# Probability products on normalised tokens in three fp32r terms, with two query-weight chunks loaded at their end

**Profile.** How to read it: one execution, slowest core, us unless ns; L and a number is a source line. 1 busy time by engine, 2 the same in 40 slices (tenths; PEclk the granted TensorE clock), 3 DMA queues, 4 the chain that set the end, 5 groups by cost and what they waited for, 6 DMA issues and landing times.

```text
span 271.9 us, 3662 instructions; the slowest of 8 cores (268.9 to 271.9 us)
## 1 busy us (share of the span) xinstructions
PE 177.1 (65%) x1418; PEld 94.1 (35%) x1418; DVE 125.3 (46%) x318; ACT 60.6 (22%) x143; POOL 54.4 (20%) x63
## 2 busy tenths in 40 slices
PE   0059599989999989999997844234743333333434
PEld 0005366866675975566222332011110000001012
DVE  0442641656365052211362199369944444554472
ACT  1633711284222142111052400021100000000012
POOL 2010400504200100000010057702762327000000
PEclk9999959999999999999999965555555555555557
DMA  6999999999999999999999999999999999999980
GB/s 152 308 334 347 334 339 339 346 337 337 342 310 354 330 370 337 321 336 337 294 333 339 337 357 337 345 342 341 346 329 328 347 305 324 347 335 350 329 316 27
DMA packets 13122, 87.81 MB, mean 323 GB/s; under 512 B 1889, under 2 KB 2305, under 8 KB 4914
## 3 DMA queue, kind: packets, MB, share of 16 engines
q1 hardware_dynamic: 7746, 52.46, 57.6%
q0 software_dynamic: 5072, 34.08, 37.0%
q10 hardware_dynamic: 288, 1.05, 1.3%
HBM read 87.45 MB, written 0.13 MB: 322 GB/s over the span
## 4 chain that ended last, share of the span: by engine, by line
PE 43%; DMA 36%; DVE 12%; issue 3%; POOL 2%; ACT 2%; another core or an unknown queue 1%; SPq 1%; DVEq 0%; POOLq 0%; ACTq 0%
DMA place<-in_uv,ab 14%; DMA place<-in_uv,expert 11%; DMA ada<-in_all 10%; PE PB L1179 6%; PE PB L978 6%; PE PB L1049 5%; PE PB L1050 4%; PE PB L1051 4%; PE PB L1227 3%; PE PB L1111 2%; PE PB L1006 2%; PE PB L1269 2%; DVE i L854 1%; PE PB L1190 1%; PE PB L1204 1%
## 5 line engine op out<-in xcount | busy, mean ns | idle before, releaser
L1269 PE MATMUL PB<-place,bias 128*32 128x256 f32 x256 | 34.5, 631 | 50.9 <-DVE bias L934 47.9
L941 DVE CUSTOM_DVE_ANT_0 place<-place,kT 128x1024 f32<-128x1024 f32 x32 | 39.2, 1225 | 34.8 <-DMA place<-in_uv,expert 33.4
L442 POOL DMA_INDIRECT place<-in_uv,expert x30 | 31.1, 1037 | 44.5 <-PE PB L1269 20.3
L978 PE MATMUL PB<-ada,cS 128*32 128x512 f32 x160 | 23.5, 671 | 20.5 <-DMA ada<-in_all 20.5
L1269 PEld LDWEIGHTS PB<-place,bias 128*32 128x32 f32 x256 | 7.9, 141 | 77.0 <-issue 76.8
L1049 PE MATMUL PB<-h_hi,wk_hi 128*128 128x512 f32 (+1 forms) x64 | 24.4, 382 | 1.0 <-DVE h_lo L657 1.0
L1050 PE MATMUL PB<-h_lo,wk_hi 128*128 128x512 f32 (+1 forms) x64 | 23.6, 368 | 0.0
L1051 PE MATMUL PB<-h_hi,wk_lo 128*128 128x512 f32 (+1 forms) x64 | 23.6, 368 | 0.0
L607 ACT ACTIVATE gelu<-dots 128x1 f32<-128x1 f32 x32 | 6.5, 203 | 74.8 <-DVE dots L941 72.1
L1011 PE MATMUL PB<-ada,cS 128*32 128x128 f32 x128 | 10.5, 376 | 15.1 <-issue 9.0
L1179 PE MATMUL PB<-place 128*128 128x384 f32 (+1 forms) x64 | 17.7, 435 | 0.0
(11 more groups left out here) (191 smaller groups left out, 233.6 us busy)
## 6 DMA issues: line engine op xcount, KB each, us to landing
ada<-in_all SPq DMA_DIRECT2D x23, 1024.0 KB, 14.4
place<-in_all SPq DMA_DIRECT2D x6, 2048.0 KB, 20.2
place<-in_all SPq DMA_DIRECT2D x12, 512.0 KB, 20.3
place<-in_all SPq DMA_DIRECT2D x1, 4096.0 KB, 18.5
place<-in_all SPq DMA_DIRECT2D x4, 1024.0 KB, 17.9
place<-in_all ACTq DMA_DIRECT2D x2, 512.0 KB, 9.0
ada<-in_all SPq DMA_DIRECT2D x1, 512.0 KB
ada<-in_all POOLq DMA_DIRECT2D x2, 256.0 KB, 37.4
```

Source lines behind the costliest of these rows:

```text
L442: nc.gpsimd.indirect_dma_start(out=gather_buffer(s % GBUF), out_offset=None, in_=uv_d[:, :], in_offset=bass.IndirectOffsetOnAxis(ap=expert ...
L941: v.tensor_tensor_reduce(products, gather_buffer(s % GBUF)[:, 0:D], h2, 1.0, 0.0, ALU.mult, ALU.add, accum_out=dots[:, s:s + 1]).then_inc( ...
L978: last = mm(PB[bank][groups[g], :], cS[:, c, :], ada[:, n % RING, g, :], start=(half == 0), stop=(half == 1))
L1269: last = mm(PB[4][groups[g], 0:T], wS[:, s % 4, :], gather_buffer(s % GBUF)[:, D + T * g:D + T * (g + 1)], start=(s == 0), stop=(s == SLOT ...
```

**Timings so far.**

- time, median of 3 runs: 274.8 us (273.81 to 275.74)
- profiled execution, slowest core: span 271.9 us
- spans of the 8 cores: 268.9 to 271.9 us
- TensorE busy: 177.1 us (65%)
- VectorE, ScalarE, GpSimd busy: 125.3, 60.6, 54.4 us
- DMA: 87.81 MB, mean 323 GB/s
- products of probabilities and tokens (L1179): 17.7 us, 64 records (two for each of 32 matmuls)
- chain that ended last: PE 43%, DMA 36%, DVE 12%

**Computes.**

```python
h_lat = modulate(rmsnorm(x_lat, g_norm[l, 0]), sh1, sc1)      # x * (g*(1+sc)) + sh, per channel
h_ctx = modulate(rmsnorm(x_ctx, g_norm[l, 0]), csh1, csc1)
qa, ka, va, qd, kd, vd = split_projection(h_lat @ w_in[l])
...                                                            # the same for the context, rope
out_a = neighbourhood_attention(qa, ka, va, ka_c, va_c, na_rel_bias[l])   # softmax(q k) v
out_d = diff_attention_latent(qd, kd, vd, kd_c, vd_c, lam)
y = merge_heads(out_a, out_d, w_out[l])
x_lat_new = x_lat + gt1 * rmsnorm(y, g_norm[l, 1])
h2 = modulate(rmsnorm(x_lat_new, g_norm[l, 2]), sh2, sc2)
q = h2 @ peer_wq                                               # top 16 of the product keys
...
act = gelu(sum(h2 * u[experts]));  out = sum(gates * act * v[experts])
```

**Change tried.** The tokens are no longer turned back. The products take the normalised, unmodulated tokens `xN`, which lie with tokens on partitions from the start, and the modulation is applied to the result: for a channel chunk, P h = scale_ctx (P_ctx x_ctx) + scale_lat (P_lat x_lat) + shift_ctx sum(P_ctx) + shift_lat sum(P_lat). ScalarE rounds `xN` and the transposed probabilities to `x_hi` and `PT_hi`, VectorE forms the remainders `x_lo` and `PT_lo`, and TensorE multiplies in three fp32r terms into one bank for the context tiles and one for the latent tiles. Eight matmuls with ones give the sums of the probabilities. For each chunk ScalarE writes one shift term, and VectorE adds three parts. `PHT` moves to the space of the keys. The score and key work is reordered a little, and the scale-2 block is multiplied in two halves. Query-weight parts 0 and 3 (1 MB and 2 MB) are both issued at the end of the products; part 3 waited for `att_done`.

```diff
             sp.wait_ge(pT_done, 3)
             load_wq(1)
-            sp.wait_ge(ph_done, NC)
+            sp.wait_ge(ph_done, 2 * NC)
             load_wq(0)
+            load_wq(3)
 
             sp.wait_ge(att_done, 1)
             load_ada(2 * SH2 + 2, 2 * GT2)
-            for k in range(3, len(WQ_PARTS)):
+            for k in range(4, len(WQ_PARTS)):
                 load_wq(k)
...
+            act.wait_ge(q_done, 1)
+            for t in range(TILES):
+                nc.scalar.copy(x_hi[:, :, t * P:(t + 1) * P], xN[:, t, :].rearrange("p (c n) -> p c n", c=NC)
+                               ).then_inc(x_hi_ready, 1)
...
+            act.wait_ge(psum_done, 2)
+            for c in range(NC):
+                nc.scalar.activation(PHT[:, c, :], PB[0][:, 0:3 * P], ACT.Copy, scale=shift(c, 0)
+                                     ).then_inc(shifts_ready, 1)
...
+            def tokens_left(first, last):
+                for t in range(first, last):
+                    dve.wait_ge(x_hi_ready, t + 1)
+                    v.tensor_tensor(x_lo[:, t, :].rearrange("p (c n) -> p c n", c=NC), xN[:, t, :].rearrange("p (c n) -> p c n", c=NC),
+                                    x_hi[:, :, t * P:(t + 1) * P].bitcast(f32), ALU.subtract).then_inc(rest_ready, 1)
...
+            def part(c, bank, scalar):
+
+                return v.scalar_tensor_tensor(PHT[:, c, :], PB[bank][:, 0:3 * P], scalar, PHT[:, c, :],
+                                              ALU.mult, ALU.add)
...
+            for c in range(NC):
+                dve.wait_ge(ph_done, 2 * c + 1)
+                own.wait()
+                own.add(part(c, 4 + 2 * (c % 2), g1c[:, c, 1:2]))
+                if c + 2 < NC:
+                    shifts(c + 2)
+                dve.wait_ge(ph_done, 2 * c + 2)
+                own.wait()
+                part(c, 5 + 2 * (c % 2), g1c[:, c, 0:1]).then_inc(ph_copied, 1)
...
-            for k in range(2):
-                pe.wait_ge(hN_copied[k], TILES)
+            pe.wait_ge(rest_ready, TILES + 3)
+            for bank, tiles in ((1, (0, 1)), (0, (2, 3))):
+                for t in tiles:
+                    n = 3 * P if t < 3 else P
+                    mm(PB[bank][:, 0:n], ones[:, 0:1].to_broadcast([P, P]), PT_hi[:, t, 0:n], start=(t == tiles[0]), stop=False)
+                    last = mm(PB[bank][:, 0:n], ones[:, 0:1].to_broadcast([P, P]), PT_lo[:, 3 * P * t:3 * P * t + n], start=False, stop=(t == tiles[1]))
+                last.then_inc(psum_done, 1)
+
             for c in range(NC):
-                out = PB[4 + (c + 1) % 4]
-                if c >= 4:
-                    pe.wait_ge(ph_copied[c % 2], (c - 4) // 2 + 1)
-                for t in (0, 3, 1, 2):
-                    n = 3 * P if t < 3 else P
-                    last = mm(out[:, 0:n], hN[:, t, c * P:(c + 1) * P], PT[:, t, 0:n], start=(t == 0), stop=(t == 2))
-                last.then_inc(ph_done, 1)
+                if c >= 2:
+                    pe.wait_ge(ph_copied, c - 1)
+                for bank, tiles in ((4 + 2 * (c % 2), (0, 1)), (5 + 2 * (c % 2), (2, 3))):
+                    for t in tiles:
+                        n = 3 * P if t < 3 else P
+                        hi, lo = x_hi[:, c, t * P:(t + 1) * P], x_lo[:, t, c * P:(c + 1) * P]
+                        mm(PB[bank][:, 0:n], hi, PT_hi[:, t, 0:n], start=(t == tiles[0]), stop=False)
+                        mm(PB[bank][:, 0:n], hi, PT_lo[:, 3 * P * t:3 * P * t + n], start=False, stop=False)
+                        last = mm(PB[bank][:, 0:n], lo, PT_hi[:, t, 0:n], start=False, stop=(t == tiles[1]))
+                    last.then_inc(ph_done, 1)
```

More of the change, by code:

```diff
@@ L105, in pieces @@
             + ada[2 * SC2 + 2:2 * SH2] + [gain[1], ("wv", P, NC * D), wo[1]] + ada[2 * SH2:2 * SH2 + 2] + wq[1:2]
-            + wq[0:1] + ada[2 * SH2 + 2:2 * GT2] + wq[3:] + [("keys0", P, PH * NK), ("keys1", P, PH * NK), gain[2]] + ada[2 * GT2:] + gates)
+            + wq[0:1] + wq[3:4] + ada[2 * SH2 + 2:2 * GT2] + wq[4:] + [("keys0", P, PH * NK), ("keys1", P, PH * NK), gain[2]] + ada[2 * GT2:] + gates)
 def program(nc, in_d, uv_d, out_d):
@@ L135, in program @@
         place13 = on("place13", [P, 2 * NC * D])
+        with ExitStack() as early:
+            PT_hi = on("PT_hi", [P, TILES, 3 * P], f32r, early)
         place2 = on("place2", [P, NC * D])
+        with ExitStack() as early:
+            x_lo = on("x_lo", [P, TILES, D], f32r, early)
+            x_hi = on("x_hi", [P, NC, TILES * P], f32r, early)
         place5 = on("place5", [P, 2 * TILES * D])
@@ L142, in program @@
         xN = place5[:, 0:TILES * D].rearrange("p (a n) -> p a n", a=TILES)
-        hN = xN
         hT = place5[:, TILES * D:].rearrange("p (c t) -> p c t", c=NC)
         wq = [p[:, :].rearrange("p (c n) -> p c n", c=NC // 2) for p in (place2, place5)]
-        PHT = place5[:, TILES * D:TILES * D + NC * 3 * P].rearrange("p (c n) -> p c n", c=NC)
         keys = place13[:, NC * D:NC * D + 2 * PH * NK].rearrange("p (r n) -> p r n", n=NK)
@@ L158, in program @@
         cS = on("cS", [P, NC, NQ])
+        ones = on("ones", [P, 2], f32r)
         mhalf = on("mhalf", [P, 4])
@@ L169, in program @@
             wk_hi = on("wk_hi", [P, KRING, 4, P], f32r, early)
+        with ExitStack() as early:
+            on("under_g2m", [P, D], f32, early)
+            PT_lo = on("PT_lo", [P, (3 * TILES - 2) * P], f32r, early)
         g2m = on("g2m", [P, D])
@@ L172, in program @@
         gg2 = on("gg2", [P, T])
-        kT = on("kT", [P, 4, LC])
+        k_all = on("k_all", [P, 4 * LC + 4 * NA_TILES * P])
+        kT = k_all[:, 0:4 * LC].rearrange("p (b n) -> p b n", b=4)
         yg, h2 = (kT[:, 2 * k:2 * k + 2, :].rearrange("p a n -> p (a n)") for k in range(2))
         x1, ypS = yg, h2
-        kTn = on("kTn", [P, 4, NA_TILES * P])
+        kTn = k_all[:, 4 * LC:].rearrange("p (b n) -> p b n", b=4)
+        PHT = k_all[:, 0:NC * 3 * P].rearrange("p (c n) -> p c n", c=NC)
         in_keys = kTn[:, :, :].rearrange("p a n -> p (a n)")
@@ L191, in program @@
         E = place2[:, 2 * D:4 * D].rearrange("p (u n) -> p u n", u=4)
-        PT = place2[:, 0:TILES * 3 * P].rearrange("p (a n) -> p a n", a=TILES)
         qN = sh2[:, 0:4 * P]
@@ L233, in program @@
         last_ready, v_gathered = sem("last_ready"), [sem(f"v_gathered{k}") for k in range(HALVED + 1)]
-        sh2_rows_ready, sh2_ready, hN_copied = sem("sh2_rows_ready"), sem("sh2_ready"), [
-            sem("hN_copied_even"), sem("hN_copied_odd")]
+        sh2_rows_ready, sh2_ready = sem("sh2_rows_ready"), sem("sh2_ready")
         gathered = [sem(f"gathered{k}") for k in range(GBUF)]
@@ L244, in program @@
             sem, ["ada_used", "rows_ready", "modc_done", "mod_ready", "bc_done", "late_ready"])
-        hl_ready, hc_ready, h_hi_ready, h_lo_ready, wk_hi_ready, wk_lo_ready, hN_done = map(
-            sem, ["hl_ready", "hc_ready", "h_hi_ready", "h_lo_ready", "wk_hi_ready", "wk_lo_ready", "hN_done"])
+        hl_ready, hc_ready, h_hi_ready, h_lo_ready, wk_hi_ready, wk_lo_ready = map(
+            sem, ["hl_ready", "hc_ready", "h_hi_ready", "h_lo_ready", "wk_hi_ready", "wk_lo_ready"])
         k_units, kctx_copied, kmul_done, k_roped, kn_copied = map(
@@ L252, in program @@
         pT_done, pT_copied, ph_done = map(sem, ["pT_done", "pT_copied", "ph_done"])
-        ph_copied = [sem("ph_copied_even"), sem("ph_copied_odd")]
+        psum_done, shifts_ready, ph_copied = map(sem, ["psum_done", "shifts_ready", "ph_copied"])
+        x_hi_ready, rest_ready = map(sem, ["x_hi_ready", "rest_ready"])
         att_done, attsq_done, attvar_ready, attrms_ready, att_ready, attT_done, attT_ready = map(
@@ L524, in copy_kn @@
                         key_weights_hi(12 + 2 * b, 14 + 2 * b)
[L526 to L529, removed]
             def exps(u):
@@ L542, in _ @@
             exps(1)
-            copy_kn(2, 4)
-            copy_h(0, 2)
+            act.wait_ge(q_done, 1)
+            for t in range(TILES):
+                nc.scalar.copy(x_hi[:, :, t * P:(t + 1) * P], xN[:, t, :].rearrange("p (c n) -> p c n", c=NC)
+                               ).then_inc(x_hi_ready, 1)
+            copy_kn(2, 3)
             exps(2)
+            copy_kn(3, 4)
             exps(3)
-            copy_h(2, TILES)
             for k, (lo, tiles) in enumerate(((0, 4), (P, 3), (2 * P, 3))):
                 act.wait_ge(pT_done, k + 1)
-                nc.scalar.copy(PT[:, 0:tiles, lo:lo + P],
+                nc.scalar.copy(PT_hi[:, 0:tiles, lo:lo + P],
                                PB[k][:, 0:tiles * P].rearrange("p (a q) -> p a q", a=tiles)).then_inc(pT_copied, 1)
-            for c in range(1, NC, 2):
-                act.wait_ge(ph_done, c + 1)
-                nc.scalar.copy(PHT[:, c, :], PB[4 + (c + 1) % 4][:, 0:3 * P]).then_inc(ph_copied[1], 1)
+            act.wait_ge(psum_done, 2)
+            for c in range(NC):
+                nc.scalar.activation(PHT[:, c, :], PB[0][:, 0:3 * P], ACT.Copy, scale=shift(c, 0)
```

(64 more changed lines are left out.)

**Effect.** Slower: a run takes 1.4% more time than it did.

The changed kernel took 279.24 us (median of 4 runs, 278.38 to 280.13), against 274.86 us for the kernel before beside it. The ratio is 1.0143, with a 95% interval of 1.0108 to 1.0178: slower, by about 4.4 us. The ratios in this document, with their intervals, compare the fast executions alone and are not quotients of the two medians printed, so they differ from those by up to 0.2% (here 1.0143 and 1.0159). The profiled execution has a span of 277.6 us on its slowest core, where it was 271.9 us. TensorE is busy for 173.6 us (before 177.1 us), VectorE for 140.4 us (125.3 us), and the DMA engines move the same 87.82 MB.

The account below looks back on a forecast made before the run. The prediction took the DMA engines as the bound: 87.8 MB at 338 GB/s is 260 us, with 4 us of start and 8 us of tail 272 us, the span. It forecast 274.4 us, range 272.4 to 276.2 us.

Parts of the forecast that it names:

- The bound: Whole kernel: sixteen DMA engines busy from 4 to 264 us; 87.8 MB at 338 GB/s is 260 us.
- the two query-weight chunks issued sooner: Loads around the attention output: issuing the two chunks sooner closes one dip, worth 0.4 us.
- The dip: DMA share of 0.89 between 130 and 134 us, as loads waited for the attention output; closing it worth 0.4 us.
- The experts are known 3 to 4 us earlier: Search for experts: TensorE's gain, perhaps shrunk to 3 or 4 us by VectorE, makes experts known that much earlier.
- The gathers go into queues that are already full: Gathers of the experts: issued earlier, but into full queues, with no byte dropped.
- The last gather lands when it did: End of the kernel: no byte is dropped, so the last gather still lands at 264.6 us.
- The products were sized: Products on TensorE: 1.8 us a chunk, 14.6 us for eight, plus 1.3 us column sums, against 17.5 us before.
- the gain of nearly 6 us: TensorE: 4.2 + 17.5 - 14.6 - 1.3 us, which VectorE's additions may shrink to 3 or 4 us.
- The way to slower: Products finish late through VectorE's serial additions, loads behind come too late, DMA idle 4 us: 278.5 us.

**Why the prediction was wrong.**

The main cause of the loss is one line: the 2 MB query-weight part that is issued at the end of the products, ahead of the two 1 MB pieces of adaLN weights (the modulation's) that the second norm's shift needs. With that load alone put back behind them, the changed kernel took 274.94 us, 1.0022 of the kernel before (0.9999 to 1.0045). With that load alone moved forward in the kernel before, it took 279.92 us, 1.0192 (1.0141 to 1.0243). The forecast was 274.4 us, with 6 chances in 100 for slower by over 1%; it was 279.24 us.

- **The bound was right.** The forecast said that the bytes set the time, 87.8 MB at some 338 GB/s. That holds as long as the DMA engines always have work: in every kernel whose engines had work throughout, the time is 274 to 275 us.
- **The step that failed: the two query-weight chunks issued sooner were counted as a gain of 0.4 us that fills a dip, and their cost to the loads behind them was left out.** Only the 2 MB chunk had moved; the 1 MB one was issued at the end of the products before, too. The dip held no gain: the share of 0.89 from 130 to 134 us was followed by 1.10 in the next 4 us, and from 130 to 146 us the engines of the median core lost nothing before. And what is issued sooner stands in front of what is issued later. The adaLN pieces, issued from 125.3 to 127 us on the slowest core, met 2048 KB (2.1 MB) more ahead of them, and 2.1 MB at 338 GB/s are 6.2 us. The last adaLN half started at 144.3 us instead of 138.4 us, 5.9 us later. With that load alone put back the half started 5.0 us sooner, and with it alone moved forward in the kernel before, 7.0 us later. The Trainium skill, DMA: Bandwidth & Descriptors, section "Queues, rings and completion order", says that each DMA engine takes the descriptors of a queue in ring order. By that rule the adaLN pieces wait for the query weights issued ahead of them, and the traces agree: the piece in the chain took 19.81 us from issue to landing, and 12.42 us with the load put back.
- **"The experts are known 3 to 4 us earlier" failed with it.** The attention output did come 3.6 us earlier (121.4 us instead of 125.0 us, medians of the cores), and then TensorE sat idle for 6.63 us on the slowest core, and for up to 8.3 us on others, waiting for the first of the two pieces. The query projection started 8.0 us later and the key scores 8.8 us later (162.0 us instead of 153.2 us).
- **"The gathers go into queues that are already full" failed as a result.** The queues were full only until the loads that depend on no result were done. By 130 us all loads had been issued that can go before the second norm is done; the next 3.5 MB wait for it, and the gathers (the indirect loads of the experts' rows) wait for the search. Both came late, and the engines ran dry twice. The first of the 3.5 MB was issued at 152.8 us on the slowest core, where it was 145.5 us, and the share was 0.77 and 0.73 from 150 to 158 us. The first gather was issued at 166.29 us instead of 157.39 us on the slowest cores, and the share was 0.41 from 166 to 170 us. From 146 to 178 us the engines were idle for 5.0 us in the median core, 0.2 us before. Those 4.8 us more are of the size of the result's 4.4 us and of the 5.7 us between the profiled spans. "The last gather lands when it did" failed by as much: 270.2 us instead of 264.6 us on the slowest cores. The search had some slack before the engines ran dry: with the load order put back the key scores started 3.4 us later than before (156.6 us) and the engines were idle for 0.3 us; 8.8 us later they were idle for 5.0 us, which leaves about 4 us of slack by my estimate (8.8 less 4.8).
- **The products were sized within 1 us.** The forecast had them at 14.6 us, with 1.3 us for the sums of the probabilities, instead of 17.5 us. From their first matmul to the attention it was 16.3 us instead of 18.4 us; both hold some 0.9 us of other matmuls, which leaves 15.4 us, and the sums took 1.3 us in front of them. VectorE's three additions a chunk took 0.61 us each, 1.8 us a chunk where 2 us had been estimated, and before the last chunk they held TensorE up by 0.23 us on one core and on no other. The forecast shrank the gain of nearly 6 us to 3 or 4 us for those additions. It came to 3.6 us, but put together otherwise: the sums and products began 3.2 us earlier (where 4.2 us of transposes were gone), took 0.7 us less than the old products in place of the 1.6 us forecast, and the attention behind them took 0.4 us longer. That the figure was hit is in part luck.
- **The way to slower had the right sum and the wrong cause.** It had the engines idle for 4 us and the time at 278.5 us, because the products would end late. They ended 3.9 us early (the attention started at 117.3 us instead of 121.3 us); the load order did it.
- **The lower clock added to the delay; with the load order put back it was there too, and nothing was lost.** TensorE stood idle for 6.63 us, and the granted clock was 0.70 from 138 to 142 us and 0.50, which is 1.2 GHz, from 142 to 146 us, where it was 1.00 before: an adaLN half took 1.93 us instead of 1.07 us, and the projection 8.8 us instead of 7.3 us in the median. The Trainium skill, TensorE: Matmul & The Clock Gate, section "HAM oscillation — how this bites in real kernels", tells of a kernel whose waits for DMA put the array back to the low clock; the trace agrees. With matmuls of no use put into the wait the projection took 7.1 us, but the fillers delayed the last half by 2 us and the kernel took 280.84 us, so how much of the 4.4 us it took was not separated. With the load order put back the projection took 8.8 us in the median as well and the kernel took 274.94 us: a search that stayed within its slack lost nothing by the low clock.

Where the gain of the products went: with the load order put back, the attention output still came 3.7 us earlier, and the time was that of the kernel before. The projection waited for adaLN pieces (starting at 146.8 us), or, with both query-weight parts behind them, for its own weights (274.62 us, 1.0014 of the kernel before, 0.9993 to 1.0036). All of these are bytes that the DMA engines, at 338 GB/s, had still to bring.

**What to carry to other kernels.**

Where the DMA engines are busy all the time, the order of the loads is the schedule: a load moved forward delays everything that it overtakes by about its own length, here 2.1 MB or 6.2 us (5.0 to 7.0 us measured), so before moving one, list what is issued behind it and who waits for that first. A bound by bytes holds only while there is always something to fetch; find the points where the next fetch depends on a result (here the loads that wait for the second norm, then the first gather, which waits for the search), and treat the path to them as critical, with the slack that the queue gives. A share below 1 in one short stretch is no gain to be had until the stretch behind it has been looked at: here 0.89 was followed by 1.10. When such a kernel loses time, look first for the stretch where the DMA share fell below 1, and then follow back the wait that kept the next load from being issued.

**What the runs showed of the hardware that was not expected.**

The cores of one execution lie apart by several microseconds in the middle of the kernel: in the kernel before, the attention ended between 124.3 and 127.6 us on the eight cores, so stages have to be compared by the median of the cores. And six matmuls put into a wait didn't keep the clock up: on the slowest core they ended 4.24 us before the awaited piece, the granted clock was still 1.00 from 138 to 142 us and 0.50 from 146 to 150 us, and the adaLN half behind them took 1.94 us, as it did at 1.2 GHz without them.
